# One hybrid conv/GLA decoder block on eight cores: convolution input of all tokens first, then a Toeplitz convolution over 32x32 transposes

## The chip, the cores and the metric

The kernel runs on one Trainium2 chip as eight copies of one program, one per core, without communication. Each core computes 4096 of the 32768 tokens (two sequences of 2048). The metric is the device time in microseconds of the slowest of the eight cores; lower is better.

## What is computed

From `reference.py`, cut (D = 1024; one layer):

```python
h = rms_norm(x, norm_g)
(c_val, c_gate, c_z, q, k, v, g_lr, g_r, m_conv, m_gla) = jnp.split(h @ w_in, IN_SPLITS, axis=-1)
u = c_val * sigmoid(c_gate)
u = causal_depthwise_conv(u, conv_w) + conv_b        # 31 taps, 1024 channels
u = silu(layer_norm(u, ln_g, ln_b)) * silu(c_z)      # norm over channels
y_conv = u @ w_conv_out
log_a = log_sigmoid(g_lr @ gate_w2 + gate_b) / 16
o = rms_norm(gla_chunked(q, k, v, log_a), gla_norm_g)
y_gla = (o * silu(g_r)) @ w_gla_out
y = sigmoid(m_conv) * y_conv + sigmoid(m_gla) * y_gla
return rms_norm(x + y @ w_out, final_g)
```

## The kernel before

A core's tokens are cut into 8 tiles of 512. The weights are 96 units of 256 KB (128x1024, bf16). The float32 weights are first converted by DMAs of POOL's queue from one DRAM tensor into another (`w_b`, line 269, two to four units each), and SP's queue then loads units from `w_b` into 18 SBUF slots (`ensure`, line 295), always 18 units ahead of the use; all 96 units are loaded again for each tile. Activations are kept transposed (channels on partitions) in `hT`.

Order of one tile `t` (function `tile`): eight times `glu` (two projections of 8 matmuls, line 325, the gate's tanh on ACT, the product on DVE, line 395); each product goes with a 30-token halo (POOL, lines 393 and 398) to a DRAM scratch `usc` (SP, line 400) and is read back in four shifted copies (`shift`, line 407). Then the value projection (`wide_tm`, line 545). Then the convolution: per 128 channels 32 matmuls of a quarter of the array each (`conv_mm`, line 416), followed by 8 quarter matmuls with a matrix of ones that add up the LayerNorm's sums over channels (`conv_stat`, line 435); `conv_rstd` makes mean and 1/deviation. `qk` follows, `ln` applies the LayerNorm (POOL subtracts, line 455, DVE multiplies, line 458, ACT does the silu), the GLA gate projection, then the GLA chunks (`gla_a`, `gla_b`, `gla_c`) with projections as filler between, the three projections of the merge (`g_wco`, `g_mg`, `g_wgo`, lines 325 and 335), and the output projection `wout` (line 686) with the residual add on DVE (line 693) and the final norm (`fin`, DVE line 679). Loading x, its RMSNorm and the transposes (`pre_load`, `pre_elem`, `pre_pe`, line 370) of tile t+1 run inside tile t.

Nothing plans the order at run time: `Sched` records operations as the Python code lists them, each engine executes its own list in that order, and every wait is a semaphore wait in front of an instruction. So an instruction that waits holds up everything behind it on its engine, and on SP's and POOL's lists the DMAs behind it. `next_pbank` hands out PSUM banks in turn from a set.

## Time and profile before

| what | value |
|---|---|
| runs shown (slowest core) | 1851.43, 1846.40, 1847.46 us; median 1847.46 us |
| profiled execution | its span on the slowest core (core 2) is its own time here: 1856.7 us, 0.5% above the median |
| spans of the eight cores | 1835.5 to 1856.7 us, granted clocks 0.928 to 0.936 |
| busy share | PE 81%, ACT 36%, DVE 35%, POOL 22% |
| DMA | 324.53 MB, mean 175 GB/s |

The profile's engines are PE (TensorE), PEld (its weight loads), DVE (VectorE), ACT (ScalarE), POOL (GpSimd) and SP (SyncE, which only issues DMAs). "L325" is line 325 of the kernel. "idle before, <-X" is the time for which the engine stood still in front of an instruction and what ended that. PEclk is the clock granted to TensorE as a share of 2.4 GHz.

### The profile page before, as it was taken

The page shows a single profiled execution, that of the slowest core. Times are in us where ns is not written, and L with a number is a line of the kernel's source. Part 1 is how long each engine was busy: PE and PEld are TensorE (multiplying, and loading weights), DVE is VectorE, ACT ScalarE, POOL GpSimd, SP SyncE. Part 2 cuts the span into 40 slices and gives each one's busy share as a digit, 9 for nine tenths or more (in the row PEclk, how much of TensorE's full clock was granted, in tenths as well). Part 3 has the DMA queues.
Part 4 walks back from the last instruction along what each step waited for, and adds up shares of the span by engine and source line. Part 5 has one row for each costly group of instructions (what it writes and reads, how often), then busy time and mean ns, then how long its engine had stood idle before and what let it go on. Part 6 is the DMA issues. An engine that isn't in the chain of part 4 may idle for free.

```text
span 1856.7 us, 29222 instructions; the slowest of 8 cores (1835.5 to 1856.7 us)
## 1 busy us (share of the span) xinstructions
PE 1501.1 (81%) x9440; PEld 716.2 (39%) x9440; DVE 656.8 (35%) x1032; ACT 666.6 (36%) x1160; POOL 400.8 (22%) x618
## 2 busy tenths in 40 slices
PE   0434102998999989998999899998999899989996
PEld 0111001444445434543444344443454344434442
DVE  1202000443434343434254334434343434343533
ACT  1201001453255334533354325533453345433531
POOL 0202000322132222222042213222322222220412
PEclk9867556999999999999999999999999999999998
DMA  6989998654875468554946496557755594649451
GB/s 111 150 145 156 107 115 148 206 195 145 214 201 187 154 196 234 157 193 130 268 144 217 117 234 208 177 155 222 200 183 174 169 252 144 202 136 267 151 173 54
DMA packets 172627, 324.53 MB, mean 175 GB/s; under 512 B 19648, under 2 KB 60736, under 8 KB 171712
## 3 DMA queue, kind: packets, MB, share of 16 engines
q1 hardware_dynamic: 171072, 297.37, 54.9%
q0 software_dynamic: 1408, 25.30, 12.3%
q8 instruction: 81, 1.33, 0.3%
q14 instruction: 66, 0.54, 0.1%
HBM read 322.20 MB, written 50.86 MB: 201 GB/s over the span
## 4 chain that ended last, share of the span: by engine, by line
PE 66%; SPq 8%; DVE 6%; issue 6%; DMA 6%; ACT 4%; POOL 3%; another core or an unknown queue 3%; DVEq 0%; POOLq 0%; ACTq 0%
PE ps_pb L325 28%; PE ps_pb L335 12%; PE ps_pb L545 11%; PE ps_pb L416 6%; PE ps_pb L686 4%; SPq L407 4%; SPq L295 3%; DMA usc<-sb_u 2%; DMA w_b<-w 2%; DMA sb_xa<-x 2%; DVE sb_big L469 2%; DVE sb_big L635 2%; ACT sb_HP L671 1%; SPq L400 1%
## 5 line engine op out<-in xcount | busy, mean ns | idle before, releaser
L325 PE MATMUL ps_pb<-sb_hT,sb_wn 128*128 128x512 bf16 x3072 | 708.4, 387 | 86.2 <-DMA sb_wn<-w_b 45.1
L325 PEld LDWEIGHTS ps_pb<-sb_hT,sb_wn 128*128 128x128 bf16 x3072 | 302.1, 99 | 455.2 <-issue 123.9
L416 PE MATMUL ps_pb<-sb_big,sb_wn 128*32 128x512 bf16 x2048 | 130.5, 394 | 146.6 <-DMA sb_wn<-w_b 128.6
L335 PE MATMUL ps_pb<-sb_big,sb_wn 128*128 128x512 bf16 x1024 | 237.3, 379 | 10.5 <-DVE sb_big L635 10.5
L545 PE MATMUL ps_pb<-sb_wn,sb_hT 128*128 128x512 bf16 x1024 | 226.6, 382 | 9.9 <-DVE sb_u L395 9.9
L455 POOL TENSOR_TENSOR sb_U<-sb_U,sb_FP 128x512 f32<-128x512 f32 x64 | 90.2, 1439 | 394.8 <-DVE sb_FP L441 394.8
L545 PEld LDWEIGHTS ps_pb<-sb_wn,sb_hT 128*128 128x128 bf16 x1024 | 100.7, 98 | 133.2 <-issue 14.2
L335 PEld LDWEIGHTS ps_pb<-sb_big,sb_wn 128*128 128x128 bf16 x1024 | 98.1, 98 | 124.7 <-issue 14.2
L416 PEld LDWEIGHTS ps_pb<-sb_big,sb_wn 128*32 128x32 bf16 x2048 | 60.6, 99 | 207.2 <-issue 166.2
L429 DVE CAST sb_HP<-sb_U 128x512 bf16<-128x512 f32 x64 | 27.4, 427 | 282.2 <-ACT sb_U L421 282.2
L819 POOL TENSOR_TENSOR sb_yb<-sb_FP 128x512 bf16<-128x512 f32 x64 | 81.0, 1265 | 208.2 <-DVE sb_FP L816 208.2
L421 ACT ACTIVATE sb_U<-ps_pb,sb_pp 128x512 f32<-128x512 f32 x64 | 44.0, 687 | 216.4 <-PE ps_pb L416 216.3
L572 POOL TENSOR_SCALAR sb_Rbf<-sb_Tst,sb_gar 128x256 bf16<-128x256 f32 x128 | 65.8, 531 | 251.5 <-DVE sb_Tst L616 251.5
L686 PE MATMUL ps_pb<-sb_wn,sb_yb 128*128 128x512 bf16 x512 | 112.9, 379 | 2.3 <-issue 2.3
L390 ACT ACTIVATE sb_FP<-ps_pb 128x512 f32<-128x512 f32 x64 | 38.2, 598 | 201.2 <-PE ps_pb L325 193.0
L395 DVE SCALAR_TENSOR_TENSOR sb_u<-sb_FP,ps_pb 128x512 bf16<-128x512 f32 x64 | 44.0, 688 | 184.7 <-POOL sb_u L393 87.3
L809 ACT ACTIVATE sb_FP<-ps_pb 128x512 f32<-128x512 f32 x64 | 38.3, 598 | 184.5 <-PE ps_pb L325 157.7
L635 DVE SCALAR_TENSOR_TENSOR sb_big<-ps_pb,sb_sso,sb_sgr 128x256 bf16<-128x256 f32 x128 | 61.9, 484 | 87.3 <-POOL sb_sso L630 76.9
L361 DVE SCALAR_TENSOR_TENSOR sb_hb<-sb_xa,sb_ssx,sb_Gn 128x1024 bf16<-128x1024 f32 x32 | 41.1, 1285 | 138.4 <-POOL sb_ssx L358 138.4
L398 POOL COPY sb_halo<-sb_u 128x30 bf16<-128x30 bf16 x64 | 49.4, 771 | 138.0 <-DVE sb_u L395 138.0
L686 PEld LDWEIGHTS ps_pb<-sb_wn,sb_yb 128*128 128x128 bf16 x512 | 49.6, 98 | 64.3 <-issue 5.6
L816 DVE SCALAR_TENSOR_TENSOR sb_FP<-sb_FP,ps_pb 128x512 f32<-128x512 f32 x64 | 43.9, 686 | 80.5 <-PE ps_pb L335 79.4
(90 smaller groups left out, 1477.2 us busy)
## 6 DMA issues: line engine op xcount, KB each, us to landing
sb_wn<-w_b SPq DMA_DIRECT2D x768, 256.0 KB, 4.1
sb_big<-usc SPq DMA_DIRECT2D x256, 135.0 KB, 5.8
w_b<-w POOLq DMA_DIRECT2D x17, 1024.0 KB, 54.4
sb_xa<-x SPq DMA_DIRECT2D x32, 512.0 KB, 4.6
sb_U<-x SPq DMA_DIRECT2D x32, 512.0 KB, 4.9
out<-sb_U SPq DMA_DIRECT2D x32, 512.0 KB, 6.6
usc<-sb_u SPq DMA_DIRECT2D x64, 136.0 KB, 6.9
w_b<-w POOLq DMA_DIRECT2D x14, 512.0 KB, 32.1
```

Source lines behind the costliest of these rows:

```text
L295: S.op("sp", lambda e, slot=slot, uid=uid: e.dma_start(out=wn[:, slot, :], in_=w_b[uid]), reads=[B["w_b"][uid]], writes=[B["wn"][slot]], d ...
L325: S.op("pe", lambda e, bi=bi, kc=kc, wap=wap: e.matmul(pb[bi][:], lhsT=wap[:, kc * 128:(kc + 1) * 128], rhs=hT[:, hbuf, kc, :], start=(kc ...
L335: S.op("pe", lambda e, bi=bi, kc=kc, wap=wap: e.matmul(pb[bi][:], lhsT=wap[:, kc * 128:(kc + 1) * 128], rhs=src[:, kc, :], start=(kc == 0) ...
L398: S.op("pool", lambda e, ub=ub, c=c: e.tensor_copy(out=halo[:, c, 0:30], in_=u[:, ub, 512:542]), reads=[B["u"][ub]], writes=[B["halo"][c]])
L407: S.op("sp", lambda e, c=c, g=g, src=src: e.dma_start(out=u4[32 * g:32 * g + 32, c, :, 0:540], in_=src), reads=[B["usc"][ub]], writes=[B[" ...
L416: S.op("pe", lambda e, cbk=cbk, j=j, b=b, c=c, wap=wap: e.matmul(pb[cbk][32 * b:32 * b + 32, :], lhsT=wap[:, b * 256 + j * 32:b * 256 + j ...
L455: S.op("pool", lambda e, c=c: e.tensor_tensor(out=U1[:, c, :], in0=U1[:, c, :], in1=FP[:, MU, :], op=ALU.subtract), reads=[B["U1"][c], B[" ...
L545: S.op("pe", lambda e, bi=bi, kc=kc, s=s, wap=wap: e.matmul(pb[bi][:], lhsT=hT[:, hbuf, kc, s * 128:(s + 1) * 128], rhs=wap[:, (kc % 2) * ...
L572: S.op("pool", lambda e, p=p, h=h, s=s: e.tensor_scalar(out=Rbf[:, p, h, :], in0=Tst[:, h, :], scalar1=gar[:, h, s:s + 1], scalar2=1.0, op ...
L635: S.op("dve", lambda e, h=h, ob=ob, oc=oc: e.scalar_tensor_tensor(out=on[:, p, h * 256:(h + 1) * 256], in0=pb[ob][:, oc:oc + 256], scalar= ...
L686: S.op("pe", lambda e: e.matmul(pb[bi][:], lhsT=yb[:, kc, s * 128:(s + 1) * 128], rhs=wap[:, (kc % 2) * 512:(kc % 2) * 512 + 512], start=( ...
L819: S.op("pool", lambda e, c=c, t1=t1, g2=g2: e.tensor_tensor(out=yb[:, c, :], in0=FP[:, t1, :], in1=FP[:, g2, :], op=ALU.add), reads=[B["FP ...
```

## The change

The work is put in two phases.

**First, the convolution's input for all tokens.** The first 16 units (the conv gate and value weights) are converted straight into the 18 SBUF slots (`load_first`) and stay there. For all 8 tiles x is loaded, normed and transposed and `glu` runs for channel groups 0 to 2 (`NA` = 3); `hT` of all tiles stays in SBUF, and tiles 2 to 7 are also stored to DRAM (`h_dump`). Then `glu` runs for groups 3 to 7, each over all 8 tiles. The product `u` (128 channels x 512 tokens) is turned by one DVE 32x32 transpose into `uT`, in which a partition holds a position within a block of 32 tokens, for four sets of 32 channels. The convolution is now a product with a Toeplitz matrix: for four channels at a time one 128x128 block-diagonal matrix for the same block of 32 tokens and one for the block before (`conv_bank`: 8 matmuls of 128 columns for 16 channels). The matrices are spread from loaded taps by DVE copies (`expand`, four for 32 channels). Results go by ACT into `cstg`, are turned back by a float32 DVE transpose, and stored to the DRAM scratch `uc_d` (`conv_out`). The other 72 units are converted one at a time (`cast`), 6 beside groups 0 to 2, 40 beside groups 3 to 7, each waiting for that step's `u`, and 26 in tile 0.

**Then the tiles**, without `glu`, convolution, x load and transposes. Tile t+1's convolution results are loaded into `U1` during tile t (`u1_load`), and `stat_c` adds them up over the 8 groups on POOL and DVE; `stat_split` splits the sums into two bf16 parts, and `stat_fin` takes 4 matmuls with ones instead of 64 quarter ones. In `ln` DVE now does the subtraction and POOL the multiplication. In tile 0 the last group's convolution and stores, the reload of all 8 groups and their sums lie inside the tile itself (`in_v`, `in_r`). The old DRAM scratch `usc`, the halo copies and the shifted loads are gone; `h_load` brings `hT` of tiles 2 to 7 back. Weights are loaded 72 units per tile instead of 96. The residual has a buffer of its own (`Xr`).

Core of the diff:

```diff
+        def load_first(uid):
+            S.op("pool", lambda e: e.dma_start(out=wn[:, uid, :], in_=w_f[uid]), writes=[B["wn"][uid]],
+                 dma_sem=newsem("wf%d" % uid))
+
+        tap_sems = [newsem("tap0"), newsem("tap1")]
+
+        def load_taps(c):
+            S.op("pool", lambda e: e.dma_start(out=taps[:, c % 2].rearrange("p a b c -> p (a b c)"), in_=tz_d[c]),
+                 writes=[B["taps"][c % 2]], dma_sem=tap_sems[c % 2])
...
-        def issue_casts(upto, step=4):
-            upto = min(upto, N_U)
-            while cast_pos[0] < upto:
-                a = cast_pos[0]
-                b_ = min(a + step, upto)
-                S.op("pool", lambda e, a=a, b_=b_: e.dma_start(out=w_b[a:b_], in_=w_f[a:b_]),
-                     writes=B["w_b"][a:b_], dma_sem=newsem("cn%d" % a))
-                cast_pos[0] = b_
+        def cast(n=1, after=()):
+            for _ in range(n):
+                m = cast_pos[0]
+                if m >= N2:
+                    return
+                S.op("pool", lambda e, m=m: e.dma_start(out=w_b[m], in_=w_f[N1 + m]),
+                     reads=list(after), writes=[B["w_b"][m]], dma_sem=newsem("cn%d" % m))
+                cast_pos[0] += 1
+
+        for uid in range(2 * NA):
+            load_first(uid)
...
+        def h_dump(t):
+            hap, hbf = hTv(t)
+            S.op("sp", lambda e: e.dma_start(out=h_d[t], in_=hap.rearrange("p c t -> p (c t)")),
+                 reads=[hbf], writes=[B["h_d"][t]], dma_sem=newsem("hd%d" % t))
...
+        def glu(t, c):
+            k = ngl[0] % 2
+            ngl[0] += 1
+            sl = c % 4
+            sq_, j0 = t // TPS, 1 + (t % TPS) * (T // 32)
+            bg = proj((wn[:, U_CG(c), :], B["wn"][U_CG(c)]), hTv(t))
+            S.op("act", lambda e: e.activation(out=th[:, k, :], in_=pb[bg][:], func=AF.Tanh, scale=0.5),
+                 reads=[PB[bg]], writes=[B["th"][k]])
+            bv = proj((wn[:, U_CV(c), :], B["wn"][U_CV(c)]), hTv(t))
+            S.op("dve", lambda e: e.scalar_tensor_tensor(
+                out=u[:, k, :], in0=th[:, k, :], scalar=1.0, in1=pb[bv][:], op0=ALU.add, op1=ALU.mult),
+                reads=[PB[bv], B["th"][k]], writes=[B["u"][k]])
+            S.op("dve", lambda e: e.transpose(
+                out=uT[:, sl, :, sq_, j0:j0 + 16].rearrange("p c j -> p j c"),
+                in_=u[:, k, :].rearrange("p (j c) -> p j c", j=16)),
+                reads=[B["u"][k]], writes=[B["uT"][sl]])
+            return B["u"][k]
...
+        def expand(upto):
+            while tz_pos[0] <= min(upto, 31):
+                n = tz_pos[0]
+                tz_pos[0] += 1
+                c, q = n // 4, n % 4
+                if q == 0 and c + 1 < 8 and c >= 1:
+                    load_taps(c + 1)
+                for i in range(4):
+                    S.op("dve", lambda e, i=i, n=n, c=c, q=q: e.tensor_copy(
+                        out=TZ[32 * i:32 * i + 32, n % 2, :, :, 32 * i:32 * i + 32],
+                        in_=taps[32 * i:32 * i + 32, c % 2, 8 * q:8 * q + 8, :, :]),
+                        reads=[B["taps"][c % 2]], writes=[B["TZ"][4 * (n % 2) + i]])
...
+        def conv_bank(c, b):
+            n = c * 4 + b // 2
+            if b % 2 == 0:
+                expand(n + 1)
+            sl, k = c % 4, n % 2
+            bi = next_pbank()
+            for q in range(4):
+                for pz in range(2):
+                    S.op("pe", lambda e, q=q, pz=pz: e.matmul(
+                        pb[bi][:, q * 128:(q + 1) * 128].rearrange("p (s j) -> p s j", s=2),
+                        lhsT=TZ[:, k, (b % 2) * 4 + q, pz, :], rhs=uT[:, sl, 4 * b + q, :, 1 - pz:65 - pz],
+                        start=(pz == 0), stop=(pz == 1)),
+                        reads=B["TZ"][4 * k:4 * k + 4] + [B["uT"][sl]], writes=[PB[bi]])
+            S.op("act", lambda e: e.activation(
+                out=cstg[:, c % 2, 4 * b:4 * b + 4, :].rearrange("p a b -> p (a b)"), in_=pb[bi][:],
+                func=AF.Copy, scale=0.5), reads=[PB[bi]], writes=[B["cstg"][c % 2]])
+            if b == 7:
+                for t in range(n_tiles):
+                    outq.append((c, t))
+
...
+        def conv_out(n):
+            for _ in range(n):
+                if not outq:
+                    return
+                c, t = outq.pop(0)
+                r = nuc[0] % 4
+                nuc[0] += 1
+                S.op("dve", lambda e, c=c, t=t, r=r: e.transpose(
+                    out=ucv[:, r, :].rearrange("p (j c) -> p j c", j=16),
+                    in_=cstg[:, c % 2, :, 16 * t:16 * t + 16].rearrange("p c j -> p j c")),
+                    reads=[B["cstg"][c % 2]], writes=[B["ucv"][r]])
+                S.op("sp", lambda e, c=c, t=t, r=r: e.dma_start(out=uc_d[t, c], in_=ucv[:, r, :]),
+                     reads=[B["ucv"][r]], writes=[B["uc"][t][c]], dma_sem=uc_sems[r])
...
+        def stat_c(c):
+            k = c % 2
+            if c == 1:
+                S.op("pool", lambda e: e.tensor_tensor(out=acc[:, 0, :], in0=U1[:, 0, :], in1=U1[:, 1, :], op=ALU.add),
+                     reads=B["U1"][0:2], writes=[B["acc"][0]])
+            elif c > 1:
+                S.op("pool", lambda e: e.tensor_tensor(out=acc[:, 0, :], in0=acc[:, 0, :], in1=U1[:, c, :], op=ALU.add),
+                     reads=[B["U1"][c], B["acc"][0]], writes=[B["acc"][0]])
+            S.op("act", lambda e: e.activation(out=sq[:, k, :], in_=U1[:, c, :], func=AF.Square, bias=pp[:, c:c + 1]),
+                 reads=[B["U1"][c], B["pp"]], writes=[B["sq"][k]])
+            if c == 1:
+                S.op("dve", lambda e: e.tensor_tensor(out=acc[:, 1, :], in0=sq[:, 0, :], in1=sq[:, 1, :], op=ALU.add),
+                     reads=B["sq"], writes=[B["acc"][1]])
+            elif c > 1:
+                S.op("dve", lambda e: e.tensor_tensor(out=acc[:, 1, :], in0=acc[:, 1, :], in1=sq[:, k, :], op=ALU.add),
+                     reads=[B["sq"][k], B["acc"][1]], writes=[B["acc"][1]])
...
+        def stat_split():
+            for i in range(2):
+                S.op("dve", lambda e, i=i: e.tensor_copy(out=hl[:, 2 * i, :], in_=acc[:, i, :]),
+                     reads=[B["acc"][i]], writes=[B["hl"][2 * i]])
+                S.op("dve", lambda e, i=i: e.tensor_tensor(out=hl[:, 2 * i + 1, :], in0=acc[:, i, :],
+                                                           in1=hl[:, 2 * i, :], op=ALU.subtract),
+                     reads=[B["acc"][i], B["hl"][2 * i]], writes=[B["hl"][2 * i + 1]])
+
+        def stat_fin():
+            bk = [next_pbank(), next_pbank()]
+            for i in range(2):
+                for k in range(2):
+                    S.op("pe", lambda e, i=i, k=k: e.matmul(pb[bk[i]][:], lhsT=onesb[:], rhs=hl[:, 2 * i + k, :],
+                                                            start=(k == 0), stop=(k == 1)),
+                         reads=[B["onesb"], B["hl"][2 * i + k]], writes=[PB[bk[i]]])
...
-            S.op("pool", lambda e, c=c: e.tensor_tensor(out=U1[:, c, :], in0=U1[:, c, :], in1=FP[:, MU, :],
-                                                        op=ALU.subtract),
-                 reads=[B["U1"][c], B["FP"][MU]], writes=[B["U1"][c]])
-            S.op("dve", lambda e, c=c: e.tensor_tensor(out=U1[:, c, :], in0=U1[:, c, :], in1=FP[:, RS, :],
-                                                       op=ALU.mult),
+            S.op("dve", lambda e, c=c: e.scalar_tensor_tensor(
+                out=U1[:, c, :], in0=U1[:, c, :], scalar=pp[:, c:c + 1], in1=FP[:, MU, :],
+                op0=ALU.add, op1=ALU.subtract),
+                reads=[B["U1"][c], B["FP"][MU], B["pp"]], writes=[B["U1"][c]])
+            S.op("pool", lambda e, c=c: e.tensor_tensor(out=U1[:, c, :], in0=U1[:, c, :], in1=FP[:, RS, :],
+                                                        op=ALU.mult),
...
+            def in_v(i):
                 if t == 0:
-                    issue_casts(2 * c + 2 + NR + 8)
-                glu(t, c)
-                if c < 4:
-                    decay_scan(c)
+                    conv_bank(7, i)
+                    cast(1, [B["vT"][i % 4]])
+                    if i % 2 == 1:
+                        conv_out(1)
+                        u1_load(0, i // 2)
+                elif i < 4:
+                    store(t - 1, i)
+                if i < 4:
+                    decay_scan(i)
                 else:
-                    decay_sub(c - 4)
-                if t > 0 and c in (0, 1, 2):
-                    store(t - 1, c)
...
+            def in_r(i):
+                if i == 0:
+                    decay_exp()
+                    rbf(t, 0)
+                if t == 0:
+                    cast(1, [B["sgr"][i % 4]])
+                    conv_out(2)
+                    if i < 3:
+                        u1_load(0, 4 + i)
+                    if i == 4:
+                        u1_load(0, 7)
+                    if i < 7:
+                        stat_c(i)
+                else:
+                    ln(i)
+
...
+            if t >= 1 and more:
+                h_load(t + 1)
...
+            if more:
+                for c in range(8):
+                    u1_load(t + 1, c)
...
+                    stat_c(c)
+            if more:
+                stat_split()
...
+        for t in range(n_tiles):
+            nx = t + 1 < n_tiles
+            for c in range(NA):
+                glu(t, c)
+                if nx and c < 2:
+                    for s_ in (2 * c, 2 * c + 1):
+                        pre_elem(t + 1, s_)
+                        if t + 2 < n_tiles:
+                            pre_load(t + 2, s_)
+                if nx and c > 0:
+                    for s_ in (2 * c - 2, 2 * c - 1):
+                        pre_pe(t + 1, s_)
...
+            if nx and t + 1 >= 2:
+                h_dump(t + 1)
...
+            if t >= 1:
+                for _ in range(2):
+                    if 2 * NA + 2 * (t - 1) + _ < N1:
+                        load_first(2 * NA + 2 * (t - 1) + _)
+            if t == 4:
+                load_taps(0)
+                load_taps(1)
+            if t >= 2:
+                cast(1)
...
+        todo = [(0, 1), (2, 3), (4,), (5,), (6,)]
+        ensure(NR)
+        for c in range(NA, 8):
+            banks = [(cc, b) for cc in todo[c - NA] for b in range(8)]
+            per = len(banks) // 8
+            for t in range(n_tiles):
+                ub = glu(t, c)
+                for cc, b in banks[per * t:per * t + per]:
+                    conv_bank(cc, b)
+                conv_out(2)
+                cast(1, [ub])
+                if c == 7 and t == 6:
```

What the change moves, at the three places that the prediction speaks of (`sb_hT`, `sb_hT_62` and `sb_hTx` hold the transposed input, `sb_uT` the turned product, `sb_TZ` the Toeplitz matrices, `sb_U_77` is `U1`).

PE at the program's start, before:

```order
L370 MATMUL ps_pb<-sb_identb,sb_hb 128x128 x32
L484 MATMUL ps_pb<-sb_hT,sb_wglr 32x512 x8
L495 MATMUL ps_pb<-sb_glr,sb_gw 128x512 x4
L325 MATMUL ps_pb<-sb_hT,sb_wn 128x512 x128
L545 MATMUL ps_pb<-sb_wn,sb_hT 128x512 x64
L416 MATMUL ps_pb<-sb_big,sb_wn 32x512 x64
```

and now:

```order
L459 MATMUL ps_pb<-sb_identb,sb_hb 128x128 x32
L420 MATMUL ps_pb<-sb_hT_62,sb_wn 128x512 x32
L459 MATMUL ps_pb<-sb_identb,sb_hb 128x128 x16
L420 MATMUL ps_pb<-sb_hT_62,sb_wn 128x512 x16
L459 MATMUL ps_pb<-sb_identb,sb_hb 128x128 x16
L420 MATMUL ps_pb<-sb_hT_62,sb_wn 128x512 x32
```

In place of one tile's whole work, 48 projection matmuls of each tile stand between the transposes of the next one.

DVE in the second stretch (a step of channel group 3 or 4), before, where the product stood between the scans of the gate:

```order
L395 SCALAR_TENSOR_TENSOR sb_u<-sb_FP,ps_pb 128x512
L512 SCALAR_TENSOR_TENSOR sb_FP<-sb_scanm,sb_FP 128x512
L395 SCALAR_TENSOR_TENSOR sb_u<-sb_FP,ps_pb 128x512
L518 TENSOR_TENSOR sb_FP<-sb_FP 128x512
L395 SCALAR_TENSOR_TENSOR sb_u<-sb_FP,ps_pb 128x512
```

and now:

```order
L491 SCALAR_TENSOR_TENSOR sb_u<-sb_th,ps_pb 128x512
L494 STREAM_TRANSPOSE sb_uT<-sb_u 128x16x32
L510 COPY sb_TZ<-sb_taps 32x16x32 x4
L547 STREAM_TRANSPOSE sb_ucv<-sb_cstg 128x512 x2
L491 SCALAR_TENSOR_TENSOR sb_u<-sb_th,ps_pb 128x512
```

Behind the product DVE now turns it, spreads taps, and turns two finished pieces of 512 tokens back.

SP's list in tile 0, before, and (second fence) now:

```order
L295 DMA sb_wn<-w_b 128x1024 x19
L400 DMA usc<-sb_u 128x544
L295 DMA sb_wn<-w_b 128x1024 x2
L400 DMA usc<-sb_u 128x544
L407 DMA sb_big<-usc 32x4x540 x4
```

```order
L389 DMA sb_wn<-w_b 128x1024 x4
L551 DMA uc_d<-sb_ucv 128x512 x2
L557 DMA sb_U_77<-uc_d 128x512
L551 DMA uc_d<-sb_ucv 128x512 x2
L557 DMA sb_U_77<-uc_d 128x512
L551 DMA uc_d<-sb_ucv 128x512 x2
L389 DMA sb_wn<-w_b 128x1024 x4
L551 DMA uc_d<-sb_ucv 128x512 x2
L557 DMA sb_U_77<-uc_d 128x512
L389 DMA sb_wn<-w_b 128x1024 x15
```

Weight loads, stores of convolution results and their reloads now alternate in one list, and the last reload stands in front of 15 weight loads.

## Rows read from the trace of the kernel before

**Rows 1.** Stretches: start:end us, length, busy us (instructions) of PE, PEld, DVE, ACT, POOL, PEclk, DMA share, GB/s.

```profile
0.00:100.00 100.00, 22.38 (x108) 10.45 (x108) 15.63 (x20) 18.24 (x24) 16.67 (x38) 0.91 0.84 127
200.00:300.00 100.00, 3.84 (x40) 1.57 (x40) 0.43 (x1) 1.27 (x2) 0.00 (x0) 0.52 0.99 111
...
465.90:665.70 199.80, 187.66 (x1182) 89.58 (x1180) 81.61 (x129) 83.31 (x145) 47.76 (x72) 0.97 0.64 186
665.70:863.60 197.90, 184.56 (x1181) 88.76 (x1180) 81.67 (x129) 83.32 (x145) 47.77 (x72) 0.99 0.64 188
...
1656.60:1856.70 200.10, 177.77 (x1129) 85.64 (x1128) 79.47 (x127) 70.01 (x128) 45.55 (x66) 0.97 0.55 162
```

**Rows 2.** Who waited for whom, PE, whole span: us in total, times, longest us.

```profile
PE ps_pb L416 <- DMA sb_wn<-w_b: 128.6, 3, 87.7
PE ps_pb L370 <- DVE sb_hb L361: 53.6, 4, 39.4
PE ps_pb L325 <- DMA sb_wn<-w_b: 45.1, 3, 25.4
```

**Rows 3.** DMA from 250 to 300 us: queue, packets, MB, share of 16 engines; issues, median to landing.

```profile
q0 software_dynamic: 239, 5.21, 94.7%
q1 hardware_dynamic: 240, 0.23, 2.4%
...
sb_big<-usc SPq DMA_DIRECT2D x3, 135.0 KB, 57.5
```

**Rows 4.** PE in order of time, two places: start us, us, what, count.

```profile
756.10 0.39 PE L581 MATMUL ps_pb<-sb_qs,sb_ks 128*128 128x128 bf16 x4
756.32 0.39 PE L585 MATMUL ps_pb<-sb_identb,sb_ks 128*128 128x128 bf16 x4
...
1827.14 13.98 PE L686 MATMUL ps_pb<-sb_wn,sb_yb 128*128 128x512 bf16 x64
```

**Rows 5.** DMA queues and issues of the whole span, from the page.

```profile
q1 hardware_dynamic: 171072, 297.37, 54.9%
...
sb_wn<-w_b SPq DMA_DIRECT2D x768, 256.0 KB, 4.1
```

**Rows 6.** Groups of PE instructions in one tile (865.5 to 1063.5 us): busy us, mean ns, idle before.

```profile
L325 PE MATMUL ps_pb<-sb_hT,sb_wn 128*128 128x512 bf16 x384 | 88.7, 388 | 6.6 <-DVE sb_U L693 6.4 <-issue 0.2
...
L416 PE MATMUL ps_pb<-sb_big,sb_wn 128*32 128x512 bf16 x256 | 15.5, 379 | 1.8 <-issue 1.7
...
L435 PE MATMUL ps_pb<-sb_HP,sb_onesb 128*32 128x512 bf16 x64 | 5.0, 380 | 1.1 <-DVE sb_HP L429 1.0
...
L370 PE MATMUL ps_pb<-sb_identb,sb_hb 128*128 128x128 bf16 x32 | 2.4, 219 | 0.0
```

**Rows 7.** Groups of DVE and POOL, whole span: busy us, mean ns, idle before.

```profile
L455 POOL TENSOR_TENSOR sb_U<-sb_U,sb_FP 128x512 f32<-128x512 f32 x64 | 90.2, 1439 | 394.8 <-DVE sb_FP L441 394.8
...
L458 DVE TENSOR_TENSOR sb_U<-sb_U,sb_FP 128x512 f32<-128x512 f32 x64 | 55.3, 896 | 17.5 <-ACT sb_FP L451 17.5
...
L395 DVE SCALAR_TENSOR_TENSOR sb_u<-sb_FP,ps_pb 128x512 bf16<-128x512 f32 x64 | 44.0, 688 | 184.7 <-POOL sb_u L393 87.3 <-PE ps_pb L325 81.9 <-ACT sb_FP L390 11.8
...
L361 DVE SCALAR_TENSOR_TENSOR sb_hb<-sb_xa,sb_ssx,sb_Gn 128x1024 bf16<-128x1024 f32 x32 | 41.1, 1285 | 138.4 <-POOL sb_ssx L358 138.4
...
L429 DVE CAST sb_HP<-sb_U 128x512 bf16<-128x512 f32 x64 | 27.4, 427 | 282.2 <-ACT sb_U L421 282.2
```

**Rows 8.** PE's waits in one tile (863 to 1063 us): us in total, times, longest us.

```profile
PE ps_pb L325 <- DVE sb_U L693: 6.4, 2, 4.6
PE ps_pb L601 <- DVE sb_big L588: 2.0, 2, 1.1
...
PE ps_pb L335 <- DVE sb_big L635: 1.2, 1, 1.2
```

**Rows 9.** PE and DVE in order of time at the border of tiles 1 and 2.

```profile
661.60 0.68 DVE L693 SCALAR_TENSOR_TENSOR sb_U<-ps_pb,sb_U 128x512 f32<-128x512 f32 x1
...
662.43 3.57 PE L325 MATMUL ps_pb<-sb_hT,sb_wn 128*128 128x512 bf16 x8 [4.70 <-DVE sb_U L693]
```

**Rows 10.** Stretches of 2 us there: length, PE busy, PEclk, DMA share, GB/s.

```profile
660.00:662.00 2.00, 0.00 (x0) 0.50 0.48 170
662.00:664.00 2.00, 1.57 (x4) 0.50 0.00 0
...
668.00:670.00 2.00, 2.00 (x11) 1.00 0.20 77
```

600 lines of the change are left out of this document (305 added, 295 removed).

## The prediction

> **What bounds the kernel now.** I read the stretches first, then who waited for whom, then the DMA queues, then single rows. The stretches show two regimes [rows 1]: up to 465.9 us, the first tile, PE works for less than half of the time (22 of the first 100 us, 4 of 100 between 200 and 300 us); after that it is busy for about 185 of each 198 us, while DVE and ACT have about 82. So the tiles are bound by TensorE, and the first tile by something else. The waits say by what: 128.6 us for weights in front of the convolution, 45.1 us for weights in front of projections, 53.6 us for the first normed x [rows 2]. Between 250 and 300 us the queue that converts weights (q0) takes 94.7% of all DMA time and moves 5.21 MB of output, and a 135 KB reload beside it takes 57.5 us to land [rows 3]. The clock follows the gaps: 0.52 granted in the idle stretch, 0.97 to 0.99 in the tiles [rows 1].
>
> The length of the steady tiles: from 465.9 to 1656.6 us there are six, so 198.5 us each; first tile 465.9, last with its tail 200.1.
>
> **Prices.** 64 full matmuls in a row last 13.98 us, of which about 0.16 us is the tail of the last one: 0.216 us each, 1.73 us for one projection of 8. Four matmuls of 128 columns start 0.22 us before the next group: 0.056 us each [rows 4]. One converted unit (0.262 MB): 50 us x 0.947 / 5.21 MB x 0.262 = 2.4 us of all 16 engines [rows 3]. Plain traffic: 297.37 MB in 54.9% of 1856.7 us, so 256 KB cost 0.90 us [rows 5].
>
> **Steady tiles.** Gone per tile: 16 projections (128 matmuls), 27.6 us; the convolution, 256 quarter matmuls four at a time, 64 x 0.216 = 13.8 us; 64 quarter matmuls of the LayerNorm sums, 3.5 us; 32 transposes, 1.8 us; the idle time before the convolution and its sums, 1.8 + 1.1 us and some drain, 3.5 us in all [rows 6]. The busy figures of those groups are larger because tails of neighbouring matmuls overlap. Added: 4 matmuls for the sums, 0.9 us. That gives 198.5 - 49.3 = 149.2 us, taken as 149. The sums' new work lies beside PE: seven POOL additions at 1.4 us and seven DVE additions at about 0.9 us [rows 7], spread over the 42 us of the merge projections. The subtraction and multiplication in `ln` swap engines at about the same price. I keep the stalls that remain: 6.4 us at the tile's border, 2.0 and 1.2 us in the GLA chunks [rows 8]. The border stall is DVE's: each residual add waits behind the final norm of the slice before [rows 9], and nothing in that chain changes; it comes back as slow matmuls too, for the granted clock is at 0.50, the 1.2 GHz level, behind the gap and at 1.00, 2.4 GHz, again 6 us later [rows 10]. Which PSUM bank the next tile meets first does change (the two sums take two turns), so this stall may move by some us either way. If the LayerNorm chain is late, what waits is the first `cz` multiply on DVE and behind it the GLA masks; this is a rival below.
>
> **Start.** Before the first projection can run, x of tile 0, the norm's scale and constants (2.75 MB, 9.8 us) and six converted units (14.4 us) share the engines: 24 us, then landing 4 us [rows 5], the norm (DVE 1.3 us, ACT, POOL), transposes and their copy, about 7 us: 35 us. Before, the first transposes stood at 39.4 us [rows 2].
>
> **First stretch (groups 0 to 2, 8 tiles).** PE needs 384 matmuls (83 us) and 224 transposes (12.5 us): 95 us. The DMA engines need, in tiles 2 to 5, x 7.2 us, the store of `hT` 3.6 us, three converted units 7.1 us: 18 us per tile against PE's 12, and 9.5 us more in tile 4 for two tap tables (each as large as two units). Tile by tile the larger of the two: 12 + 16 + 18 + 18 + 28 + 18 + 12 + 10 = 132 us, less one tile that x is ahead, 12 us: 120 us. It ends at 155 us. The bounds are 95 us (all DMAs hidden) and 132.
>
> A rule of the Trainium skill would make this shorter. In DMA: Bandwidth & Descriptors, section Bandwidth, HBM binds transfers at about 358 GB/s per core; a conversion from DRAM to DRAM reads 512 KB and writes 256 KB, which by that rule is 2.2 us, near the 2.4 us of the row [rows 3], but a conversion straight into SBUF would move only the 512 KB through HBM, 1.5 us, an estimate by that page. By it 16 units and two tap tables cost 18 us less and the end comes at about 1542 us; by the row, which shows no conversion into SBUF, at 1560 us.
>
> **Second stretch (groups 3 to 7, 40 steps).** PE: 640 matmuls, 138 us, and the convolution of seven groups, 448 matmuls of 128 columns at 0.056 us, 25 us: 163 us. DMA: 40 units 95 us, six tap tables 28 us, 50 stores of results 45 us, 18 weight loads 16 us: 184 us. DVE: 40 products at 0.69 us, 28 us; 112 tap copies at 0.43 us (the row of a one-input copy of that size), 48 us; 90 transposes (40 in, 50 out) [rows 7]. No row shows a 32x32 transpose; the bounds are 0.43 us (the fastest row with 512 elements per partition) and 0.90 us (the slowest two-input row), and I take 0.69, the commonest row of that size [rows 7]: 62 us, 138 us in all, which lies beside PE; at 0.90 it is 157 us and still does. DVE would set the pace above 1.2 us per transpose. I take the DMAs' 183 us: end at 338 us. If the conversions were cheaper, PE's 163 us would be the end of it.
>
> VectorE: DVE Perf Modes, section The three transpose paths, gives 311 ns for a 128x128 bf16 transpose; four of these make 1.24 us, an estimate by that page and above my upper bound, by which DVE needs 188 us in this stretch and the kernel ends 5 us later. No row here shows it.
>
> **First tile.** PE needs 149 us and 3.6 us for the last group's convolution. The new wait: `stat_fin` stands in PE's list behind the third `qk` projection, 36 us into the tile, and needs the last group's result, which is stored, reloaded and summed. By then 18 conversions have been issued, one each 2 us: 43 us of DMA time. The store and the reload stand in SP's list behind some 20 transfers of 256 KB (18 us), and packets of both queues take turns, as the 57.5 us landing shows [rows 3]. 43 + 18 + 4 us of landing + 4.5 us of sums = 69 us: a stall of 33 us. Behind the reload in SP's list stand the weight loads, so nothing overtakes it. First tile: 149 + 3.6 + 32 = 184 us; end at 522 us. The bounds are 447 us, if every DMA is hidden, and about 570 us, if the first stretch gains nothing from looking ahead (12 us) and the reload takes the 57.5 us of rows 3 on top of the queue instead of 20.
>
> **Sum.** 522 + 6 x 149 + 152 (the last stretch, 200.1 less the same work and without a next tile, with the same 15.6 us tail) = 1568 us against 1856.7 us in the profiled execution. The median of the runs is 9 us lower, so the forecast is **1560 us**. DMA issue itself costs nothing here: SP issues fewer weight loads (576 for 768) and the 320 transfers of the scratch give way to 128.
>
> **Rivals.**
> 1. *The conversions are hidden.* Then the head is 35 + 95 + 164 + 149 + 4 = 447 us and the total 1493, or **1484 us**. For it: they are issued step by step behind `u`, not all at once. Against: the sums of DMA time above exceed PE's in every stretch.
> 2. *The LayerNorm chain binds each tile.* Sums, `stat_fin`, `ln` on DVE and POOL (1.44 us each, in turn behind the GLA's state copies) run at the tile's border, where DVE is already late [rows 8, 9]. If the second half of them is waited for, eight POOL multiplies, 12 us per tile, come on top: 1568 + 7 x 12 = 1652, or **1643 us**. Against: the value and gate projections give it 28 us of cover.
> 3. *DVE binds the second stretch.* At twice my upper bound, 1.8 us per transpose (the turned side is strided), DVE needs 28 + 48 + 162 = 238 us, 55 us more than the DMAs: **1615 us**. Against: no row of this size without a scan is that slow.
> 4. *The stores starve: slower than before.* In rows 3's stretch a 135 KB reload took 57.5 us; four in flight make 14.4 us each. If each of the 50 stores of the second stretch took that, with the four `ucv` buffers, the stretch would last 720 us and the kernel about **2097 us**. It is slower than before from 9.4 us per store (50 x 9.4 = 183 + 287). Against: there the whole rest of the weights was queued; now each step puts in one unit, and a step that lasts longer puts in no more.
>
> **How the numbers follow.** Chances: forecast 0.54 (own range 1530 to 1600 us), rival 1 0.20, rival 2 0.15, rival 3 0.07, rival 4 0.04 (of which 0.03 are slower than before by over 0.3%). The range of 8 in 10 reaches from below rival 1's time to above rival 2's: 1480 to 1650 us. Faster by over 0.3%, about what a measurement of this kernel can tell: 0.96; within 0.3%: 0.01; slower: 0.03.
>
> **What would show it.** In the changed profile PE should be at work by about 35 us, the first 48-matmul groups should be 12 to 18 us apart with waits for x, the second stretch should last about 183 us with a DMA share near 1, PE should show one wait of some 30 us at `stat_fin` in tile 0, and tiles 1 to 6 should be 149 us apart. A second stretch of 163 us and no such wait is rival 1; tiles of 160 us are rival 2; DVE busy all through the second stretch is rival 3. I am wrong in kind if the steady tiles are not shorter by about 49 us.

## The result: 1672.5 us, faster than before, but outside the predicted range

Before, the runs beside it gave a median of 1847.5 us (3 runs); the changed kernel gives 1672.5 us (1666.0 to 1675.8, 4 runs), a ratio of 0.9034 with a 95% interval of 0.9005 to 0.9062. The forecast was 1560 us with a range of 1480 to 1650 us: the sign was right, the gain came out at 175 us where 287 was forecast. Some executions of this program have a lower clock on one die and last longer; the comparisons leave them out.

The profiled execution has a span of 1664.4 us on core 5. Its stretches, with the columns of [rows 1]; the first five are start, first stretch, second stretch, first tile up to `stat_fin`, first tile behind it, then come tiles 1 and 2 and the last tile:

```profile
0.00:29.40 29.40, 4.04 (x32) 3.11 (x33) 5.82 (x9) 9.87 (x13) 6.60 (x18) 1.00 0.88 215
29.40:178.00 148.60, 110.61 (x608) 52.86 (x609) 102.24 (x77) 72.86 (x110) 43.73 (x77) 0.92 0.68 176
178.00:389.60 211.60, 176.33 (x1102) 89.86 (x1101) 194.91 (x243) 58.10 (x98) 22.35 (x45) 0.96 0.64 141
389.60:469.90 80.30, 36.82 (x217) 18.40 (x217) 39.74 (x57) 29.41 (x40) 20.60 (x31) 0.77 0.95 205
469.90:610.10 140.20, 117.61 (x581) 54.76 (x582) 70.34 (x106) 54.33 (x104) 49.51 (x58) 0.91 0.57 155
610.10:760.30 150.20, 138.44 (x704) 65.58 (x705) 71.80 (x117) 65.51 (x120) 45.91 (x55) 0.99 0.56 176
760.30:910.30 150.00, 138.44 (x704) 65.68 (x705) 71.80 (x117) 65.43 (x120) 45.88 (x55) 0.99 0.55 176
1510.70:1664.40 153.70, 130.41 (x664) 62.48 (x664) 64.87 (x104) 54.16 (x104) 35.85 (x50) 0.94 0.40 127
```

Against the forecast's sum (1568 us in a profiled execution): start 29.4 for 35, first stretch 148.6 for 120, second 211.6 for 183, first tile 220.5 (80.3 + 140.2) for 184, six tiles 900.6 for 894, last 153.7 for 152. The differences, -5.6 + 28.6 + 28.6 + 36.5 + 6.6 + 1.7, are the 96.4 us of the span. The other 16 us of the miss of 112 are the step from execution to median: I took 8 to 9 us off, and the median of these runs lies 8 us above the profiled span.

The tiles, where most of the time is, came out as forecast: 198.5 us [rows 1] became 150. The head, all that stands before tile 1, did not. In the second stretch DVE is busy for 92% of the time and the DMA engines have a share of 0.64, where the forecast had DVE at 138 us of 183 and the DMAs near 1. DVE's groups there (busy us, mean ns, idle before):

```profile
L494 DVE STREAM_TRANSPOSE sb_uT<-sb_u 128x512 bf16<-128x512 bf16 x41 | 99.3, 2421 | 4.7 <-DVE sb_u L491 0.5
L547 DVE STREAM_TRANSPOSE sb_ucv<-sb_cstg 128x512 f32<-128x512 f32 x48 | 48.5, 1047 | 3.3 <-DMA uc_d<-sb_ucv 2.7
...
L510 DVE COPY sb_TZ<-sb_taps 32x512 bf16<-32x512 bf16 x114 | 37.7, 331 | 1.2
...
L491 DVE SCALAR_TENSOR_TENSOR sb_u<-sb_th,ps_pb 128x512 bf16<-128x512 f32 x40 | 27.7, 691 | 7.7 <-PE ps_pb L420 7.0 <-DMA w_b<-w 0.6
```

The product kept its price (691 ns; 688 in [rows 7]). The transpose of `u` costs 2.42 us and the one of the results 1.05 us, 1.66 us on average, where I had taken 0.69 with bounds of 0.43 and 0.90. The four groups add up to 213 us, 195 without overlaps: DVE fills the stretch. The DMA queues there (packets, MB, share of 16 engines) show the second misjudged price:

```profile
q0 software_dynamic: 2094, 13.34, 42.0%
q1 hardware_dynamic: 8928, 16.26, 22.1%
```

42.0% of 211.6 us for 13.34 MB makes 1.74 us per converted unit (0.262 MB), not the 2.4 us of [rows 3]; plain traffic 0.75 us per 256 KB, not 0.90. All DMA work of the stretch is 137 us, not 184. At the program's start the six conversions straight into SBUF are alone in that queue (0 to 29.4 us, DMA share 0.88):

```profile
q0 software_dynamic: 864, 1.57, 36.0%
```

36.0% of 29.4 us for 1.57 MB makes 1.77 us per unit.

PE's waits over the whole span (us in total, times, longest):

```profile
PE ps_pb L459 <- DVE sb_hb L450: 44.8, 28, 17.4
PE ps_pb L591 <- DVE sb_hl L581: 41.2, 1, 41.2
PE ps_pb L697 <- DVE sb_Xr L849: 30.2, 14, 2.4
PE ps_pb L525 <- DVE sb_TZ L510: 29.3, 18, 4.5
PE ps_pb L754 <- DVE sb_atm L741: 25.6, 16, 10.3
PE ps_pb L842 <- POOL sb_yb L980: 15.7, 7, 2.5
```

The 128.6 and 45.1 us for weights [rows 2] are gone. The second line is the stall at `stat_fin`, forecast at 33 us. The third is the border's, about 4.3 us per tile (6.4 us in the tile of [rows 8]). The fourth is new: tap matrices that DVE spreads too late, because its list is full of transposes. The 10.3 us of the fifth are in the first tile alone. The last is new too, 2.2 us per tile: the output projection waits for POOL's `yb`.

### The profile page after: what moved, and what is told of

The parts are those of the page before. It is cut to its first block, busy times and chain, and to the rows that moved or that the text cites. A ratio compares the mean times of both kernels' runs of the same rounds, so it can differ in the third digit from the quotient of the medians.

```text
span 1664.4 us, 24588 instructions; the slowest of 8 cores (1651.4 to 1664.4 us)
## 1 busy us (share of the span) xinstructions
PE 1409.0 (85%) x7424; PEld 675.9 (41%) x7424; DVE 908.9 (55%) x1296; ACT 671.4 (40%) x1181; POOL 454.9 (27%) x611
## 4 chain that ended last, share of the span: by engine, by line
PE 56%; DVE 15%; issue 10%; DMA 8%; POOL 5%; ACT 5%; SPq 1%; DVEq 0%; POOLq 0%; ACTq 0%
PE ps_pb L420 26%; PE ps_pb L433 13%; PE ps_pb L697 11%; DMA uc_d<-sb_ucv 3%; DMA sb_xa<-x 3%; PE ps_pb L842 2%; DVE sb_ucv L547 2%; ACT sb_HP L827 2%; DVE sb_aconv L623 2%; DVE sb_on L788 2%; DVE sb_TZ L510 1%; DVE sb_Xr L849 1%; DVE sb_hb L450 1%; POOL sb_sso L783 1%; DMA w_b<-w 1%
## 5 line engine op out<-in xcount | busy, mean ns | idle before, releaser
L420 PE MATMUL ps_pb<-sb_hT,sb_wn 128*128 128x512 bf16 x2304 | 532.3, 384 | 2.9 <-ACT sb_hT L462 2.9
L420 PEld LDWEIGHTS ps_pb<-sb_hT,sb_wn 128*128 128x128 bf16 x2304 | 226.0, 99 | 265.8 <-issue 17.9
L420 PE MATMUL ps_pb<-sb_hTx,sb_wn 128*128 128x512 bf16 x768 | 180.1, 391 | 8.8 <-ACT sb_hTx L462 8.6
L980 POOL TENSOR_TENSOR sb_yb<-sb_FP 128x512 bf16<-128x512 f32 x64 | 96.4, 1506 | 247.9 <-DVE sb_FP L977 247.8
L494 DVE STREAM_TRANSPOSE sb_uT<-sb_u 128x512 bf16<-128x512 bf16 x64 | 155.0, 2421 | 7.1 <-DVE sb_u L491 0.5
L433 PE MATMUL ps_pb<-sb_aconv,sb_wn 128*128 128x512 bf16 x512 | 120.9, 379 | 9.8 <-DVE sb_on L788 9.8
L433 PE MATMUL ps_pb<-sb_agla,sb_wn 128*128 128x512 bf16 x512 | 119.7, 379 | 0.0
L420 PEld LDWEIGHTS ps_pb<-sb_hTx,sb_wn 128*128 128x128 bf16 x768 | 75.1, 100 | 97.0 <-issue 20.3
L788 DVE SCALAR_TENSOR_TENSOR sb_on<-ps_pb,sb_sso,sb_sgr 128x256 bf16<-128x256 f32 x128 | 61.9, 484 | 86.8 <-POOL sb_sso L783 76.7
L963 DVE SCALAR_TENSOR_TENSOR sb_FP<-sb_yb,ps_pb 128x512 f32<-128x512 bf16 x64 | 44.1, 688 | 103.5 <-POOL sb_yb L980 60.6
L547 DVE STREAM_TRANSPOSE sb_ucv<-sb_cstg 128x512 f32<-128x512 f32 x64 | 64.9, 1046 | 28.8 <-DMA uc_d<-sb_ucv 28.2
```

Of the source, the lines that this page charges most:

```text
L420: S.op("pe", lambda e, bi=bi, kc=kc, wap=wap: e.matmul(pb[bi][:], lhsT=wap[:, kc * 128:(kc + 1) * 128], rhs=hap[:, kc, :], start=(kc == 0) ...
L433: S.op("pe", lambda e, bi=bi, kc=kc, wap=wap: e.matmul(pb[bi][:], lhsT=wap[:, kc * 128:(kc + 1) * 128], rhs=src[:, kc, :], start=(kc == 0) ...
L494: S.op("dve", lambda e: e.transpose(out=uT[:, sl, :, sq_, j0:j0 + 16].rearrange("p c j -> p j c"), in_=u[:, k, :].rearrange("p (j c) -> p ...
L547: S.op("dve", lambda e, c=c, t=t, r=r: e.transpose(out=ucv[:, r, :].rearrange("p (j c) -> p j c", j=16), in_=cstg[:, c % 2, :, 16 * t:16 * ...
L788: S.op("dve", lambda e, h=h, ob=ob, oc=oc: e.scalar_tensor_tensor(out=on[:, p, h * 256:(h + 1) * 256], in0=pb[ob][:, oc:oc + 256], scalar= ...
L963: S.op("dve", lambda e, by=by, t1=t1, c=c: e.scalar_tensor_tensor(out=FP[:, t1, :], in0=yb[:, c, :], scalar=1.0, in1=pb[by][:], op0=ALU.ad ...
```

## The experiments

One table for all runs. The stages are medians over the eight cores of the profiled execution, taken from the trace: first stretch, second stretch, first tile to `stat_fin`, from there to the first matmul of tile 1, and the mean of tiles 1 to 6. Times are of that execution; ratios to the kernel before are those of all counted runs ("none": too few for an interval).

| run | first | second | to `stat_fin` | behind | tile | time | ratio, 95% interval |
|---|---|---|---|---|---|---|---|
| changed kernel | 145.0 | 208.8 | 80.8 | 129.8 | 150.1 | 1666.0 | 0.9034 (0.9005 to 0.9062) |
| e1_flat | 137.8 | 243.4 | 79.5 | 129.5 | 150.2 | 1691.2 | 0.9187 (0.9126 to 0.9247) |
| e2_back | 144.7 | 197.8 | 79.2 | 127.9 | 150.2 | 1654.0 | 0.8934 (0.8894 to 0.8974) |
| e4_fill | 140.7 | 188.6 | 79.7 | 128.4 | 150.2 | 1655.6 | none |
| e5_act | 141.5 | 188.5 | 82.3 | 128.4 | 150.2 | 1644.8 | 0.8903 (0.8842 to 0.8964) |
| e6_spread | 141.3 | 182.4 | 81.4 | 128.1 | 150.2 | 1635.5 | 0.8846 (0.8809 to 0.8884) |
| e3_early | 149.3 | 257.5 | 54.7 | 129.2 | 150.2 | 1691.3 | none |
| e15_early_paced | 146.3 | 258.9 | 51.1 | 126.5 | 150.3 | 1688.9 | 0.9090 (0.9066 to 0.9115) |
| e7_late | 147.9 | 210.5 | 50.9 | 137.8 | 150.1 | 1649.1 | 0.8931 (0.8889 to 0.8972) |
| e9_bias | 137.8 | 211.0 | 81.2 | 127.9 | 150.2 | 1658.7 | none |
| e11_taps | 131.1 | 212.4 | 81.8 | 129.0 | 150.2 | 1658.3 | 0.8955 (0.8918 to 0.8992) |
| e10_sums_on_pe | 147.6 | 210.0 | 81.2 | 135.4 | 153.5 | 1699.5 | 0.9181 (0.9142 to 0.9221) |
| e8_order | 148.2 | 211.2 | 81.4 | 127.2 | 150.1 | 1674.0 | 0.9022 (0.8982 to 0.9063) |
| e14_mc_first | 147.1 | 210.5 | 82.2 | 130.5 | 149.4 | 1669.9 | 0.8995 (0.8973 to 0.9018) |
| e16_silu_late | 145.9 | 210.6 | 81.1 | 125.3 | 149.7 | 1658.5 | 0.8957 (0.8927 to 0.8986) |
| e12_all | 129.7 | 180.4 | 54.8 | 137.2 | 150.1 | 1604.7 | 0.8651 (0.8622 to 0.8680) |
| e13_all_mc | 127.9 | 182.0 | 55.1 | 139.0 | 149.0 | 1598.9 | 0.8617 (0.8594 to 0.8641) |
| e17_all_silu_late | 128.8 | 179.0 | 55.4 | 137.7 | 149.1 | 1596.5 | 0.8622 (0.8599 to 0.8644) |

### What binds the second stretch: the transposes

**e1_flat.** The edit, shortened:

```diff
-uT = [128, 4, 32, 2, 65]; transpose out=uT[:, sl, :, sq_, j0:j0 + 16].rearrange("p c j -> p j c")
+uT = [128, 4, 2, 65, 32]; transpose out=uT[:, sl, sq_, j0:j0 + 16, :]
-rhs=uT[:, sl, 4 * b + q, :, 1 - pz:65 - pz]
+rhs=uT[:, sl, :, 1 - pz:65 - pz, 4 * b + q]
```

> Edit: the transposed u is kept with the 32 channels of a block innermost, so VectorE writes 512 elements in a row instead of 2-byte elements 260 bytes apart; the convolution's matmuls read it with a step of 64 bytes instead. Theory A (VectorE's transposes bind both stretches of the head, and the scattered 2-byte write makes them slow): the 64 transposes of u fall from 2.42 us to 1.05 us (the back transposes' time) or less, VectorE is free of 88 us in the head, the first stretch goes from 148.6 to about 120 us and the second from 211.6 to 176 to 185 us (PE's busy time, or the forecast's DMA sum): 1672 - 55 = about 1617 us. Theory B (the DMAs bind the head as forecast, VectorE is only busy beside them): transposes shorter, both stretches within 5 us of before, 1667 to 1677 us. Theory A' (the transposing itself costs the 2.4 us, not the write's stride): transposes stay at 2.4 us and the time at 1672. If the matmuls pay for the 64-byte step, those of 128 columns go up from 0.056 us: at twice that, 576 x 0.056 = 32 us are lost again, most of it in the second stretch.

Up to 400 us (busy us, mean ns, idle before):

```profile
L525 PE MATMUL ps_pb<-sb_uT,sb_TZ 128*128 128x128 bf16 x432 | 99.9, 393 | 2.9 <-DVE sb_TZ L510 2.9
...
L547 DVE STREAM_TRANSPOSE sb_ucv<-sb_cstg 128x512 f32<-128x512 f32 x48 | 48.3, 1042 | 10.5 <-ACT sb_cstg L530 8.0 <-DMA uc_d<-sb_ucv 2.0
...
L494 DVE STREAM_TRANSPOSE sb_uT<-sb_u 128x512 bf16<-128x512 bf16 x62 | 44.1, 711 | 6.9 <-DVE sb_u L491 0.5
```

The transpose falls from 2.42 to 0.71 us: it is the scattered 2-byte write that is dear, not the transposing (theory A' is out). But the matmuls now read with a step and go from 224 to 393 ns, and the stretch gets 35 us longer with TensorE busy for 98% of it. The condition written beside theory A came true, at more than twice its price, and the run alone does not decide between A and B.

**e4_fill and e5_act** do. In e4 a fill with zeros stands in for the transpose, so the convolution computes on zeros; in e5 the work is complete, DVE turns `u` into a flat buffer and ACT scatters it. The edits, shortened:

```diff
-S.op("dve", transpose(out=uT[...] scattered, in_=u))
+S.op("dve", memset(uT[:, sl, :, sq_, j0:j0 + 16], 0.0))                                # e4
+S.op("dve", transpose(out=uf[:, k, :] flat, in_=u)); one product later:                # e5
+S.op("act", activation(out=uT[:, sl, :, sq_, j0:j0 + 16], in_=uf "p (j c) -> p c j"))
```

> The 64 transposes of u are left out: a fill of the same places with zeros stands in for each, so the convolution computes on zeros. Theory A (VectorE binds the head): first stretch 148.6 to 100 to 125 us, second 211.6 to 165 to 185 us; which value tells what binds next: 120 and 183 us with a DMA share near 1 if the forecast's DMA sums are right, 95 to 111 and 163 to 176 us if PE is next and the conversions are hidden (rival 1 of the prediction). Theory B (DMAs bind already): both stretches unchanged. Time 1672 - (60 to 95) = about 1577 to 1612 under A.

> Edit: VectorE transposes u into a flat buffer (0.71 us by the run with flat uT) and ScalarE, which is busy 58 of 212 us in the second stretch, writes it from there into the old scattered layout, one product later; the matmuls read as in the changed kernel. Theory A2 (VectorE binds groups 3 and 5 to 7 of the second stretch; group 4 and the first stretch are bound by something else): as with the fill, groups 5 to 7 go from 36.4 to 32 or 33 us (TensorE's own 31.3), group 3 from 47.5 to about 40, group 4 stays at 50, the second stretch goes from 209 to 188 to 192 us, the first from 145 to 139 to 145: time 1672 - 20 to 27 = 1645 to 1652 us. Theory B (the fill's gain came from computing on zeros, or ScalarE becomes late): second stretch stays above 200 us, 1660 to 1680 us. A ScalarE copy of more than 2 us would hold up tanh and cost time.

The second stretch takes 188.6 and 188.5 us, 20 less: what theory A2 said of e5, and a little more than the 165 to 185 us of theory A for e4. (On cores 0 and 1 of e4 it lasted 208 and 206 us, and the time in the table is core 0's.) Groups 3 to 5 of the second stretch as stretches, first of the changed kernel (core 5), then of e4 (core 3):

```profile
178.00:225.60 47.60, 37.94 (x251) 20.11 (x250) 39.25 (x56) 13.15 (x22) 4.12 (x9) 0.93 0.41 83
225.60:276.00 50.40, 37.29 (x250) 19.34 (x247) 46.37 (x62) 14.34 (x24) 4.87 (x10) 0.97 0.80 188
276.00:313.00 37.00, 31.65 (x198) 16.24 (x199) 35.56 (x44) 10.16 (x17) 4.51 (x9) 1.00 0.68 150
```

```profile
163.50:203.00 39.50, 36.73 (x259) 20.78 (x258) 25.59 (x57) 13.34 (x23) 4.52 (x9) 0.96 0.51 100
203.00:252.00 49.00, 35.94 (x241) 19.61 (x239) 31.37 (x64) 14.14 (x24) 5.02 (x10) 0.86 0.83 194
252.00:284.00 32.00, 32.00 (x203) 16.77 (x201) 21.92 (x43) 10.16 (x17) 4.46 (x9) 1.00 0.86 173
```

Group 5 goes from DVE at 96% to PE at 100%, group 3 falls by 8 us, group 4 stays. So DVE bound all groups but the fourth, and PE is next, not the DMAs. The first stretch gained only 4 us (7 in e1), not the 24 us or more of theory A: there it was wrong.

**e2_back** lays the results out flat for the back transpose and lets ACT write them scattered (`cstg` as [128, 2, 128, 32] instead of [128, 2, 32, 128]).

> Edit: the convolution's results are kept with the 32 channels innermost, so the back transpose reads 512 elements in a row; ScalarE's copy out of PSUM writes 4-byte elements 128 bytes apart instead. Theory A (VectorE binds the second stretch, strides are what its transposes cost): the back transposes go from 1.05 to about 0.7 us, 50 of them in the second stretch save 17 us, the kernel 10 to 17 us: about 1658. Theory A' (the 4-byte transpose costs 1.05 us whatever the stride): no change, 1672. Theory B (DMAs bind): no change although the transposes are shorter. If ScalarE's scattered copy is slow (above 2 us for 56 copies, about 2.6 us for the PE step of 16 matmuls), PE waits for PSUM banks and the time rises.

```profile
L530 ACT ACTIVATE sb_cstg<-ps_pb 128x512 f32<-128x512 f32 x64 | 68.4, 1069 | 96.8 <-PE ps_pb L525 94.9 <-ACT sb_cstg L530 0.4
...
L548 DVE STREAM_TRANSPOSE sb_ucv<-sb_cstg 128x512 f32<-128x512 f32 x53 | 35.9, 711 | 5.5 <-DMA uc_d<-sb_ucv 4.8
```

Again 0.71 us when flat, in 4-byte type too, and the stretch is 11 us shorter, as theory A had it (10 to 17). ACT pays (1069 ns for 597) where it has time. (The rows are of the first 400 us.)

**e6_spread** asks what holds group 4. In e4, DVE had waited for one store there:

```profile
DVE sb_ucv L545 <- DMA uc_d<-sb_ucv: 21.5, 9, 13.0
```

It stood in SP's list behind eight weight loads and took 18.1 us to land. The run is e5 with these loads spread out:

```diff
-            ensure(2 * c + 2 + NR)        # behind each group
+                if c == NA and t < 6: ensure(NR + 1 + t)
+                elif c > NA and t in (2, 5): ensure(2 * c + NR - 1 + t // 4)
...
+        ensure(16 + NR)               # behind the last group
```

> Edit: as the run in which ScalarE writes the scattered layout, and besides the first tile's weight loads, of which eight stood at the end of group 3 in SP's list, are spread one per step over the second stretch. Theory G (group 4 is bound by the store that stands behind these eight loads: with the fill it took 18 us and VectorE waited 13 us for its buffer): group 4 goes from 51 to 38 to 42 us, the second stretch from 188.5 to 176 to 180 us, the time from 1643 to about 1632. Rival (group 4's DMA work as a whole binds it: its DMA share is 0.83): it stays at 49 to 51 us and the time at 1643.

Group 4 falls from 51.0 to 41.9 us (median of the cores), the second stretch by 6 us, since groups 5 and 6 take 3 us more: theory G, with a third of the gain given back, so that the stretch (182.4 us) misses its 176 to 180.

### The conversions: early or late

**e3_early, e15_early_paced.** `cast(2 if c > 3 else 1, [ub])`; in e15 also a POOL memset that reads `ub` ahead of the conversions, which then no longer hold `u`.

> Edit: from group 4 on two units are converted per step instead of one, so that all 72 are converted 6 steps before the second stretch ends and none in the first tile. Theory A (VectorE binds the second stretch, the DMAs there are 0.64 busy, and the conversions of the first tile hold up the last group's store and reload): second stretch unchanged at 211 us although 26 x 2.4 = 62 us of DMA time come on top (76 us are free there); the wait in front of stat_fin falls from 41 us to 5 to 15 us (store, reload, landing twice and 4.5 us of sums against 36 us of projections), tile 0 gets shorter by 25 to 40 us: 1632 to 1648 us. Theory B (DMAs bind the second stretch): it gets longer by about what tile 0 gains, 1665 to 1680 us. Theory C (the stall comes from the order of SP's list and the back transposes, not from the conversions): second stretch unchanged, stall unchanged, 1672 us.

> Edit: as the run with two conversions per step from group 4 on, but a small POOL operation waits for u ahead of them, so that u's buffer is not held until a conversion has landed. Theory K (VectorE's 23.9 us of waits for landed conversions are what made the second stretch 257 us): it falls to 220 to 232 us and the kernel to 1640 to 1655 us. Theory B (in that run the DMA engines were full, share 0.94 to 1.01, and the 26 conversions more cost their 1.9 us each in any case): it stays at 245 to 260 us and the kernel at 1675 to 1690 us.

Both lengthen the second stretch by 49 to 50 us, 1.9 us for each of the 26 conversions, and give 26 to 30 us back in the first tile. DVE's waits for landed conversions are gone in e15, but others have taken their place (core 4, 180 to 440 us):

```profile
DVE sb_ucv L550 <- DMA uc_d<-sb_ucv: 54.1, 7, 14.3
```

The same wait is 24.1 us in e3 (core 1), beside 23.9 us for conversions, and 2.7 us in the second stretch of the changed kernel. The stores take 9.6 us to land (2.7 there) and hold the four `ucv` buffers: this is rival 4's mechanism, at a far smaller price. In e15 the DMA share from 290 to 440 us is 0.95, and from 240 to 440 us the queue shows:

```profile
q0 software_dynamic: 2416, 17.04, 71.8%
```

That is 71.8% x 200 us / 17.04 MB x 0.262 = 2.2 us per unit. Theory K falls, B holds for these runs, though the loss is larger than the gain that B set it equal to: a conversion costs 1.74 us where the engines have room and 2.2 us, near the 2.4 of [rows 3], where they are full. My 0.64 of room was an average over groups with 0.41 and 0.80.

**e7_late** takes them out of the first tile up to `stat_fin` and issues them three per `qk` step behind it.

> Edit: in the first tile no unit is converted during the value and gate projections; the 26 that are left are converted behind stat_fin, three per step. The same DMA work, in another order. Theory A (conversions hold up the last group's stores and reloads): the stretch from the first tile's start to stat_fin falls from 81 us to 45 to 55 us (36 us of projections, then at most 10 to 15 us of wait instead of 41); unless weights come late behind it (unit 46 is wanted 20 us after stat_fin), all of it is kept: 1672 - 25 to 35 = 1637 to 1647 us. Theory C (the wait comes from the order of SP's list and the chain of transposes, stores, reloads and sums itself): the stretch stays at 70 to 81 us and the time at 1660 to 1672 us. If weights come late, waits for sb_wn appear behind stat_fin and the gain is given back there.

```profile
PE ps_pb L591 <- DVE sb_hl L581: 12.1, 1, 12.1
PE ps_pb L763 <- ACT sb_kts L745: 9.3, 1, 9.3
```

The stall falls from 41.2 to 12.1 us: 29 of it were the conversions, as theory A had it. Behind it 8 us are given back, not to late weights but to waits for ACT (9.3 us, and 5.2 for `FP`), and with them the time that A forecast. What ACT waited for, behind `stat_fin`:

```profile
ACT sb_sq L570 <- DMA sb_U<-uc_d: 16.6, 1, 16.6
...
ACT L615 <- POOL sb_U L612: 12.9, 1, 12.9
```

The first is the reload for tile 1, which now falls among the conversions (DMA share 0.98 to 1.01 from 480 to 536 us). The second is POOL's first product: POOL issues the 26 conversions at 0.48 us each, the last eleven in a row (5.28 us), ahead of it, and it starts 19.7 us behind `stat_fin` instead of 15.2. The combined runs below keep this order, and their 137 to 139 us behind `stat_fin`; how much of these come from it no run shows.

### The first stretch

**e9_bias** (`bias_setup`'s ACT operation at t = 3) and **e11_taps** (besides, `load_taps` at t = 6 instead of 4):

> Edit: the broadcast of the convolution's bias is issued as before, but the ScalarE operation that reads it stands two tiles later in its list. Theory D (ScalarE's 9.6 us wait for this transfer blocks tanh and squares behind it and is 8.5 us of the first stretch): the third tile takes 17 us instead of 24.9 and the first stretch 136 to 138 us instead of 145, time 1663 to 1666 us. Rival: the first stretch is bound by the loads of x or by VectorE, the next tile waits that much longer, and it stays at 143 to 146 us.

> Edit: as the run with the bias operation two tiles later, and besides the two tap tables are loaded in tile 6 of the first stretch, not in tile 4. Theory I (the DMAs bind tiles 2 to 6 of the first stretch, as in the prediction's sum, where the tables are 9.5 us): the waits for x shrink and the first stretch goes from 137.7 to 128 to 131 us. Rival J (the chain of square, root, product, transposes and copies per slice sets 17 us per tile there, VectorE's transposes in it): 135 to 138 us.

145.0, 137.8, 131.1 us: both in the ranges of theories D and I. The third tile went from 24.9 to 16.8 us in e9, and in e11 tiles 2 to 6 take 16.8 each (medians of the cores). One transfer of 512 KB that ACT waited for blocked tanh and squares of the whole tile; first ACT's wait for it in the changed kernel (core 5), then what is left of its waits for x in e11 (core 1):

```profile
ACT sb_ucv L374 <- DMA sb_ucv<-cb: 9.6, 1, 9.6
```

```profile
ACT sb_hb L443 <- DMA sb_xa<-x: 4.0, 6, 1.6
```

For the tables theory I was right. For what remains the runs show two limits close together. With DVE's slow transposes tiles 2 to 6 of e11 take 16.8 us alike, at DMA shares from 0.87 to 0.97, and ACT waits for x only 4.0 us in the whole stretch: this is the chain of rival J. With the fast ones (e17, core 5) tiles 2 to 4 take 15.9 to 16.4 us at shares of 0.97 to 1.00: this is the DMA engines' limit.

### The LayerNorm

**e10_sums_on_pe** undoes one part of the change: for the norms of tiles 1 to 7, `pe_stat(c)`, two matmuls with `onesb` per chunk, stands for `stat_c(c)`, and the projections beside it have five PSUM banks instead of seven.

> Edit: one part of the change undone: in tiles 1 to 7 the LayerNorm sums are made by TensorE again (two full matmuls per chunk of 128 channels on bf16 copies and squares; the first tile keeps the sums on POOL and VectorE, and the projections beside them take turns in five PSUM banks instead of seven). Theory A (TensorE binds the steady tiles, and POOL's and VectorE's additions lie beside it): 16 matmuls of 0.216 us come and 4 go, 2.6 us per tile: 150.0 to 152.6 us, seven times 18 us: about 1690 us. Rival E (the sums on POOL and VectorE are on the path at the tile's border): tiles stay at 150 us or get shorter, 1665 to 1672 us. Rival F (five banks are too few): tiles of 155 us and more, over 1705 us.

Tiles of 153.5 for 150.1 us: theory A, with 3.4 instead of 2.6 us per tile. PE itself is busy for 141.2 instead of 138.4 us of a tile (core 5 of both), as A has it; besides, the wait at the border grows from 4.3 to 8.3 us and the 2.2 us for `yb` go. So sums and banks together are worth some 20 us in the six full tiles and 6 in the first; the median rose by 25.5 us, to 1698.0. What the five banks alone cost was not tried.

**e8_order, e14_mc_first, e16_silu_late** move the first tile's normalisations: behind the first mask; between six mc projections put ahead; subtraction and product ahead, each Silu late.

> Edit on the changed kernel: in the first tile the eight normalisations stand behind the first GLA mask on VectorE and behind the copy of the keys on ScalarE, not ahead of them. Theory H (the 10.3 us wait for the first mask in the first tile is VectorE's list order): that wait goes to below 2 us and the tile's part behind stat_fin from 130 to about 120 us, time 1672 - 10 = 1662 us. Rival: the normalisations are wanted so early by the cz products that the wait only moves to another line of the first tile, and 127 to 130 us remain.

> Edit on the changed kernel: that order of projections and normalisations alone. Theory H2: the first tile's part behind stat_fin goes from 130 to 117 to 122 us, without the 10.3 us wait for the first mask and the 11.0 us wait for aconv that took its place in the run with the order alone; time 1672 - 8 to 13 = 1659 to 1664 us. Rival: it stays at 127 to 130 us, the chain is covered by nothing.

> Edit on the changed kernel: six mc projections ahead of the cz projections, and in the first tile the eight subtractions and products run ahead on VectorE and POOL behind the first mask, while each Silu stands on ScalarE only right ahead of its cz projection. Theory H3 (the 11 to 12 us of waits behind stat_fin came from ScalarE's list: each Silu waits there for POOL's product of 1.4 us, and mask copies or tanh of other projections stand behind it): these waits fall below 4 us, the first tile's part behind stat_fin goes from 130 to 116 to 121 us, and the time from 1672 to 1660 to 1664 us. Rival (POOL's eight products hold up the state copies, or the waits move again): 126 to 131 us remain.

The longest waits behind `stat_fin`, in this order (one row of each):

```profile
PE ps_pb L420 <- ACT sb_aconv L621: 11.0, 1, 11.0
```

```profile
PE ps_pb L420 <- ACT sb_yb L629: 6.4, 3, 4.9
PE ps_pb L420 <- ACT sb_aconv L621: 6.1, 1, 6.1
```

```profile
PE ps_pb L803 <- DVE sb_on L794: 9.7, 1, 9.7
```

H, H2 and H3 all fall: mask, `aconv`, tanh, `on`, the wait is 10 to 12.5 us and moves to whoever comes next. The traces show a row of normalisations behind it. In e16 (core 1):

```profile
488.13 12.84 POOL L616 TENSOR_TENSOR sb_U<-sb_U,sb_FP 128x512 f32<-128x512 f32 x8
...
503.20 1.04 POOL L789 TENSOR_TENSOR sb_sso<-sb_sso,sb_pp 128x4 f32<-128x4 f32 x1
...
504.34 2.25 DVE L794 SCALAR_TENSOR_TENSOR sb_on<-ps_pb,sb_sso,sb_sgr 128x256 bf16<-128x256 f32 x4 [4.15 <-POOL sb_sso L789]
```

Eight products fill POOL, the state copies and `sso` stand behind them, and `on` and PE wait for `sso`; DVE's eight subtractions end only 2.3 us earlier. In e8 the same row (12.83 us) holds up ACT's Silus and with them `aconv`. In e14 the products come as one, five and two; there ACT waits 5.9 us for a product twice, and POOL 3.2 us each time for DVE's subtraction. What the products cost in all stays open, since no run took them off POOL. The order in e16 is still worth 4 us of the part behind `stat_fin`; its time, 1658.2 us as a median, lies just under H3's 1660 to 1664, with the mechanism wrong.

### Together

> Edit: together: ScalarE writes the scattered layout, weight loads spread, conversions behind stat_fin in the first tile, normalisations behind the first mask, bias operation two tiles later, tap tables in tile 6, and in the second stretch a small POOL operation waits for u ahead of each conversion, so that u's buffer is not held until the conversion has landed (17.6 us of waits in the run with ScalarE's copy). If the parts add up: first stretch 130 to 138, second 168 to 178 (TensorE's 163), first tile up to stat_fin 50, behind it 122 to 128: 29 + 134 + 173 + 50 + 125 = 511 against 599 us in the changed kernel, so 1672 - 88 = 1584, between 1575 and 1605 us. If they overlap (one gain takes the other's place), above 1615 us.

> Edit: as the combined run, and in every tile six of the merge-gate (mc) projections stand ahead of the cz projections, with the first tile's normalisations one by one between them. Theory H2 (behind stat_fin the first tile waits for the chain subtraction, POOL product, Silu of the first normalised channel, wherever its instructions stand; only other projections ahead of the first cz product can cover it): the 13.0 us wait for aconv and the 6.1 us wait for FP in the first tile go, its part behind stat_fin falls from 137 to 118 to 124 us, the steady tiles stay at 150 us, the time goes from 1604 to 1586 to 1592 us. Rival: the late cz products hold up the first wco projection in all eight tiles, steady tiles 151 to 153 us, 1595 to 1615 us.

> Edit: the combined run with that order. Theory H3: the first tile's part behind stat_fin goes from 137 to 118 to 125 us, the steady tiles stay at 149 to 150 us as with the mc projections ahead, and the time goes from 1604 to 1582 to 1590 us. Rival: 130 to 139 us remain behind stat_fin, the time stays at 1594 to 1604 us.

e12 adds up to the edge of its range (1602.0 us as a median); the part that missed most is the first tile's behind `stat_fin`, 137.2 for 122 to 128 us. The best are e13 and e17 (1597.5 and 1596.5 us), better than both kernels: 0.8617 and 0.8622 of the time before, with intervals that overlap e12's. Their gain on e12 came mostly from the tiles (149 us), not from the first tile, so the theories named there fall here too. What is left in the head of e17, its first stretch, second stretch and first tile up to `stat_fin`:

```profile
28.70:157.00 128.30, 106.67 (x603) 51.73 (x604) 66.57 (x77) 92.69 (x132) 41.92 (x77) 0.95 0.79 196
157.00:343.00 186.00, 171.99 (x1102) 90.26 (x1101) 131.54 (x244) 97.10 (x138) 26.26 (x84) 0.97 0.79 166
343.00:399.70 56.70, 40.11 (x225) 19.74 (x223) 36.97 (x55) 31.25 (x42) 12.87 (x15) 0.88 0.67 195
```

PE is busy for 92% of the second stretch, DVE for 71%.

## Why the prediction was wrong, step by step

- **Steady tiles, 149 us: right** (150.1), from the list of work taken off PE. e10 confirms the sums' share. The stalls came out right by luck: the border's is 4.3 us for the 6.4 kept, and the 2.2 us for `yb`, which I did not have, make up for it. Rival 2 did not come about there.
- **Start, 35 us:** 29.4. The six conversions, at 1.77 us each for 2.4, are some 4 of the 5.6 us less.
- **Second stretch, "I take 0.69": this step failed.** I bounded a 32x32 transpose by rows of dense operations of the same size (0.43 to 0.90) and left out how it writes: 2.42 us scattered, 0.71 us flat. I had named the reason in rival 3 ("the turned side is strided") and gave it 7 in 100, because no row without a scan was that slow; but no row wrote elements 260 bytes apart either. In kind rival 3 is what happened: DVE busy all through, 1.66 us per transpose for its 1.8. Its total of 1615 us was low since it kept the other stretches as forecast.
- **The same stretch's DMA term, 184 us, was too high by 47 us**, some 34 of it because 2.4 us per conversion came from a stretch where the engines were full, the rest because plain traffic cost 0.75 us for 0.90. Right transposes alone would have made DVE the larger term (28 + 48 + 40 x 2.42 + 50 x 1.05 = 225 us) and the forecast about 1602 us. With DVE relieved, 182 to 189 us remain (e5, e6), near my 183, but for PE's sake.
- **First stretch, 120 us: this sum failed too.** The credit of 12 us for "one tile that x is ahead" did not come, and where the sum has PE's 12 us, in tiles 0 and 6, the chain that makes the normed and transposed input needs 19.0 and 16.8 (e11); that chain, with DVE's transposes in it, was not in the sum. Two waits come on top. The bias cost 7 us as a wait on ACT with the whole tile behind it, which the list of added operations should have shown me; the tables 7 us for my 10. The DMA engines' 18 us per tile were not far off (about 16 in e17). That my sum without the credit, 132 us, meets e11's 131 is luck. DVE's transposes cost 4 to 7 of the 145 us (e4, e1).
- **First tile, 184 us: the mechanism was right, two sizes off.** The stall at `stat_fin` is there, 41 us for 33, and 29 of it are the conversions (e7). Behind it 140 us for my 111: 10.3 us are the mask's wait for the normalisations, rival 2's mechanism in the one tile where value and gate projections don't cover it (in e8 it moved and did not go); about 5 us are 24 matmuls of tile 1 that my border counts in; about 6 us are stretches at a low granted clock behind the two gaps (granted 0.79, 0.50 and 0.76 over 9.7, 3.0 and 10.0 us of PE's busy time between 470 and 510 us, after 41 and 10 us in which PE stood still). The rest is small waits.
- **Rivals 1 and 4:** conversions are not hidden in the first tile; stores did not starve in the changed kernel, though one behind eight loads held group 4 (e6), and in e15 DVE waited 54 us for them.
- The Trainium skill's VectorE: DVE Perf Modes, section The three transpose paths (1.24 us for this size, an estimate by that page), lay outside my bounds on the side of the truth; measured were 0.71 us flat, below it, and 2.42 us scattered, above it. What decides is the step of the write.
- The Trainium skill's DMA: Bandwidth & Descriptors, section Bandwidth (1.5 us for a conversion straight into SBUF, an estimate by that page), is nearer to the 1.77 us measured in the start than my 2.4 us. That the target in SBUF is the reason is not shown: conversions into DRAM took 1.74 us in the second stretch.

## What to carry to other kernels

An operation that no row shows is bounded by rows with the same access pattern, not only the same size; where there is none, the upper bound stays open and the engine that does it counts as a candidate for the bound. A DMA price read where the engines are full holds only there, and a share averaged over a stretch hides the group that has no room. A stretch whose length comes out as summed is not yet bound by what was summed: look whether its steps vary with that load. Of each small set-up operation ask what stands behind it on its engine and which transfer it waits for: here one was worth as much as the whole taps' traffic.

## What the runs showed of the hardware that I had not expected

- A DVE 32x32 transpose of 128x512 takes 711 ns in 2-byte and in 4-byte type if both sides are dense; 2421 ns if it writes 2-byte elements 260 bytes apart; 1047 ns if it reads 4-byte elements 512 bytes apart.
- A matmul of 128 columns is recorded with 224 ns when it reads its moving operand (the input that streams through the array) densely and 393 ns with a step of 64 bytes; groups 5 and 6 of the second stretch grew from 31.5 and 32.6 us (e5) to 41.5 (e1), some 0.15 us for each of their 64.
- ACT copies 128x512 in 597 ns densely, and in 1069 ns when it writes 4-byte elements 128 bytes apart (e2) or turns the 2-byte layout (e5, 1067 ns).
- The same conversion costs 1.74 us of the 16 DMA engines at a share of 0.64 (second stretch) and 2.2 us at 0.95 (e15).
